# The convolution feed-forward's up product in groups of four tiles, 26 block products each

**Profiler page.** How to read it: one execution, slowest core, us unless ns; L and a number is a source line. 1 busy time by engine, 2 the same in 40 slices (tenths; PEclk the granted TensorE clock), 3 DMA queues, 4 the chain that set the end, 5 groups by cost and what they waited for, 6 DMA issues and landing times.

```text
span 2207.8 us, 34548 instructions
## 1 busy us (share of the span) xinstructions
PE 2176.3 (99%) x11792; PEld 1676.5 (76%) x11792; DVE 1251.6 (57%) x2181; ACT 541.1 (25%) x1150; POOL 1075.9 (49%) x1188
## 2 busy tenths in 40 slices
PE   9999999999999999999999999999999999999996
PEld 6676787777777777777776767777777777777775
DVE  4844675333677666661267447643336776666523
ACT  2453353111131111100135534521111411111002
POOL 4121136576646666633342111466767376665251
PEclk9999999999999999999999999999999999999998
DMA  6222114222132222122142222122221322221211
GB/s 227 96 82 68 43 65 145 77 68 85 58 128 77 76 76 76 70 75 78 39 148 93 64 69 100 65 98 72 86 77 58 111 80 83 83 77 72 79 65 50
DMA packets 53577, 184.36 MB, mean 84 GB/s; under 512 B 7426, under 2 KB 28930, under 8 KB 40002
## 3 DMA queue, kind: packets, MB, share of 16 engines
q1 hardware_dynamic: 53152, 181.31, 23.9%
q10 hardware_dynamic: 290, 1.29, 0.1%
HBM read 173.39 MB, written 9.18 MB: 83 GB/s over the span
## 4 chain that ended last, share of the span: by engine, by line
PE 92%; DVE 5%; ACT 2%; issue 1%; DMA 0%; ACTq 0%; SPq 0%; DVEq 0%
PE ps L1353 26%; PE ps L1235 23%; PE ps L1395 17%; PE ps L951 5%; PE ps L1022 3%; PE ps L985 2%; PE ps L974 2%; PE ps L1561 1%; PE ps L1173 1%; PE ps L1425 1%; PE ps L1006 1%; PE ps L1151 1%; PE ps L994 1%; PE ps L1547 1%; PE ps L1074 1%; PE ps L1037 1%
## 5 line engine op out<-in xcount | busy, mean ns | idle before, releaser
L1353 PE MATMUL ps<-lq,mreg 128*128 128x288 f32 x1008 | 251.3, 406 | 0.0
L1749 ACT ACTIVATE r<-ps 128x288 f32<-128x288 f32 (+8 forms) x266 | 114.3, 434 | 492.3 <-PE ps L1235 255.8
L1353 PEld LDWEIGHTS ps<-lq,mreg 128*128 128x128 f32 x1008 | 191.5, 190 | 52.9
L1353 PE MATMUL ps<-xT,wring 128*128 128x288 f32 x672 | 169.8, 406 | 0.0
L1353 PEld LDWEIGHTS ps<-xT,wring 128*128 128x128 f32 x672 | 127.7, 190 | 35.3
L1235 PE MATMUL ps<-r,kbuf 128*128 128x288 f32 x576 | 143.6, 406 | 0.0
L2113 ACT ACTIVATE r<-r 128x592 f32<-128x592 f32 x44 | 30.7, 697 | 424.8 <-DVE r L2818 424.8
L1235 PEld LDWEIGHTS ps<-r,kbuf 128*128 128x128 f32 x576 | 109.4, 190 | 30.2
L3008 POOL TENSOR_TENSOR kbuf<-o_mla 128x288 f32<-128x288 f32 x42 | 33.3, 793 | 199.8 <-DVE o_mla L2782 149.0
L1235 PE MATMUL ps<-xT,wring 128*128 128x288 f32 x512 | 129.6, 406 | 0.0
L1235 PEld LDWEIGHTS ps<-xT,wring 128*128 128x128 f32 x512 | 97.1, 190 | 27.6 <-issue 0.9
(11 more groups left out here) (499 smaller groups left out, 4843.6 us busy)
## 6 DMA issues: line engine op xcount, KB each, us to landing
wring<-w_stream SPq DMA_DIRECT2D x98, 1024.0 KB, 4.8
side<-w_stream SPq DMA_DIRECT2D x18, 704.0 KB, 4.3
r<-pages_in SPq DMA_DIRECT2D x80, 128.0 KB, 2.3
vbuf<-w_stream SPq DMA_DIRECT2D x12, 512.0 KB, 3.1
r<-w_stream SPq DMA_DIRECT2D x12, 512.0 KB, 3.6
wring<-w_stream SPq DMA_DIRECT2D x8, 704.0 KB, 4.0
r<-w_stream SPq DMA_DIRECT2D x6, 704.0 KB, 4.0
mreg<-pages_in SPq DMA_DIRECT2D x32, 128.0 KB, 2.0
```

Of the source, the lines that this page charges most:

```text
L1353: mm = pe.matmul(up_sum[name], ws[:, k * P:(k + 1) * P], xs[:, k, :], start=(k == 0), stop=(k == HK - 1))
L1749: return act.activation(out, in_, func, **more)
```

**Old kernel.**

- time, median of 3 runs: 2209.62 us (2208.88 to 2210.0)
- span of the profiled execution: 2207.8 us
- TensorE busy: 2176.3 us, 99%
- VectorE busy: 1251.6 us, 57%
- ScalarE busy: 541.1 us, 25%
- GpSimd busy: 1075.9 us, 49%
- chain that ended last: TensorE 92%, VectorE 5%, ScalarE 2%; the line of `up_product`, L1353, alone 26%

**Task.**

```python
def conv_ffn(x, buf, w_up, conv_w, conv_b, w_down):
    T = x.shape[1]
    up = x @ w_up                       # 1024 -> 2 * 2816
    ext = jnp.concatenate([buf, up], axis=1)
    h = conv_b + sum(ext[:, j:j + T] * conv_w[j] for j in range(CONV_W))   # width 3
    g, u = jnp.split(h, 2, axis=-1)
    return (jax.nn.silu(g) * u) @ w_down, ext[:, -(CONV_W - 1):]

x = layer_norm(DN_ALPHA * x + m, p['ln1_g'], p['ln1_b'])
f, new_conv = conv_ffn(x, conv_buf, ...)
x = layer_norm(DN_ALPHA * x + f, p['ln2_g'], p['ln2_b'])
```

**Patch.** Four tiles at a time, 26 products.

Ten groups of two pairs take the place of twenty of the seven-product pairs in each layer; the first pair stays classic and the last pair keeps its seven products (`up_last`). A group is a 4x4x2 block product: four blocks of 256 input features, four tiles of 128 output features, two halves of the tokens, with 26 products of two matmuls each. GpSimd makes 28 sums of weight blocks a group (256 columns each, `up_sums`). VectorE makes 18 sums of token blocks once a layer (576 columns each). ScalarE takes nine products out of PSUM for each group, VectorE makes the sums of products. ScalarE scales the convolution's taps and adds the bias, VectorE adds the scaled taps; ScalarE, and no longer GpSimd, copies the convolution's history and last columns. The weights of two groups are held at once. The loops over pairs are unrolled.

```diff
+N_GROUPS = KF // 2 - 1
+N_PRODUCTS, N_SUMS, N_X_SUMS = 26, 28, 18
+X_BY_POOL = ()
...
 # TensorE
+            def up_group(l, g):
+                raw, s, xu, xc = raw_units(g), gr_s, gr_xu, gr_xc
+                def part(at, w, x, start, stop):
+                    for k in range(2):
+                        mm = pe.matmul(piece(at), w[:, k * P:(k + 1) * P], x[:, k, :], start=(start and k == 0),
+                                       stop=(stop and k == 1))
+                    mm.then_inc(gr_summed.sem, 1)
...
+                if g:
+                    pe.wait_ge(*gr_added.at(l, added(g - 1, "e8a")))
+                pe.wait_ge(*gr_weights.at(l, sums(g, 0)))
...
+                x_wait(g, 1)
+                part(0, s[0], xc[1], True, False)
...
+                pe.wait_ge(*gr_kept.at(l, kept(g, "e22")))
+                pe.wait_ge(*gr_weights.at(l, sums(g, 8)))
+                x_wait(g, 9)
+                part(1, s[8], xc[9], True, True)
...
-                up_quad(l, 0, 1, True)
-                with pe.Fori(1, KF // 2) as i:
-                    for u in range(2):
-                        up_quad(l, i, u)
+                for g in range(N_GROUPS):
+                    up_group(l, g)
+                up_last(l)
...
 # ScalarE
+                def conv_h0(g, m):
...
+                    copy(conv_h[m][:, 0:CX - 2], conv_x[m][:, 0:CX - 2], ACT.Identity,
+                         bias=vec_at(V_CB, m, g), scale=vec_at(V_CW, m, g)).then_inc(gr_kept.sem, 1)
+                def conv_t1(g, m):
...
+                    copy(gr_tmp[m % 2], conv_x[m][:, 1:CX - 1], scale=vec_at(V_CW + 2 * KF, m, g)
+                         ).then_inc(gr_kept.sem, 1)
+                def conv_t2(g, m):
...
+                    act.wait_ge(*gr_added.at(l, added(g, f"a1{m}")))
+                    copy(gr_tmp[m % 2], conv_x[m][:, 2:CX], scale=vec_at(V_CW + 4 * KF, m, g)
+                         ).then_inc(gr_kept.sem, 1)
...
 # VectorE
-                        dve.tensor_scalar(out, src[:, 0:CX - 2], scalar(col), scalar(V_CB + x * KF + u),
-                                          ALU.mult, ALU.add).then_inc(conv_step.sem, 1)
...
-                        dve.scalar_tensor_tensor(out=out, in0=src[:, 1:CX - 1], scalar=scalar(col + 2 * KF),
-                                                 in1=out, op0=ALU.mult, op1=ALU.add).then_inc(conv_step.sem, 1)
...
-                        dve.scalar_tensor_tensor(out=out, in0=src[:, 2:CX], scalar=scalar(col + 4 * KF),
-                                                 in1=out, op0=ALU.mult, op1=ALU.add).then_inc(conv_done.sem, 1)
...
+                dve.tensor_tensor(xc[0], xu[1][1], xu[1][2], ALU.add).then_inc(gr_x_dve.sem, 1)
...
+                dve.tensor_tensor(xc[17], xu[1][2], xu[0][2], ALU.subtract).then_inc(gr_x_dve.sem, 1)
+                def unit_add(g, i, m, a, b, op):
...
+                    if i == 0:
+                        ins = dve.tensor_tensor(conv_x[m][:, 2:2 + HALF], a, b, op)
+                    else:
+                        dve.tensor_tensor(conv_x[m][:, 2 + HALF:CX_P], a[:, 0:SEQ - HALF], b[:, 0:SEQ - HALF], op)
+                        ins = dve.tensor_tensor(samples(conv_x[m]), new(a), new(b), op)
+                    ins.then_inc(gr_added.sem, 1)
+                def conv_a1(g, m):
...
+                        dve.wait_ge(*gr_kept.at(l, kept(g, f"t1{m}")))
+                        out = conv_h[m][:, 0:CX - 2]
+                        dve.tensor_tensor(out, out, gr_tmp[m % 2], ALU.add).then_inc(gr_added.sem, 1)
...
+                def up_frame(f):
+                    b, val = f - 1, gr_val
...
+                    if 0 <= b < N_GROUPS:
+                        dve.wait_ge(*gr_kept.at(l, kept(b, "e21")))
+                        dve.wait_ge(*gr_added.at(l, added(b, "c03a")))
+                        dve.wait_ge(*gr_summed.at(l, made(b, 25)))
+                        dve.tensor_tensor(val[4], piece(7), val[1], ALU.add).then_inc(gr_added.sem, 1)
...
+                    if 0 <= b < N_GROUPS:
+                        dve.wait_ge(*gr_added.at(l, added(b, "e16a")))
+                        dve.tensor_tensor(val[5], val[5], val[4], ALU.add).then_inc(gr_added.sem, 1)
+                    conv_a1(b, 0)
...
 # GpSimd
+            def up_sums(l, g):
+                raw, s, xu, xc = raw_units(g), gr_s, gr_xu, gr_xc
+                for ready in raw_ready(l, g):
+                    pool.wait_ge(*ready)
...
+                pool.tensor_tensor(s[0], raw[0][0], raw[0][1], ALU.add).then_inc(gr_weights.sem, 1)
+                if g:
+                    pool.wait_ge(*gr_summed.at(l, made(g - 1, 13)))
...
+                pool.tensor_tensor(s[1], raw[2][0], raw[2][3], ALU.subtract).then_inc(gr_weights.sem, 1)
...
+                pool.tensor_tensor(s[16], raw[1][2], s[13], ALU.subtract).then_inc(gr_weights.sem, 1)
...
+                for g in range(N_GROUPS):
+                    up_sums(l, g)
+                last_sums(l)
```

More of the change, by code:

```diff
@@ L199, with exists, counts, kept @@
 (D_11A, D_11, D_12A, D_12B, D_22A, D_U2, D_12, D_U3, D_22, D_21A, D_21, N_D) = tuple(range(1, 12)) + (11,)
+N_GROUPS = KF // 2 - 1
+N_PRODUCTS, N_SUMS, N_X_SUMS = 26, 28, 18
+X_BY_POOL = ()
+KEPT = (("e21", 1), ("h01", 1), ("t11", 1), ("last0", 1), ("e22", 0), ("h02", 1), ("t20", 1), ("h03", 1),
+        ("t21", 1), ("last1", 1), ("e20", 0), ("t12", 1), ("silu0", 1), ("t13", 1), ("e19", 0), ("t22", 1),
+        ("t23", 1), ("silu1", 1), ("e18", 0), ("e24", 0), ("e17", 0), ("e23", 0), ("e25", 0), ("h00", 0),
+        ("t10", 0),)
+ADDED = (("c11b", 1), ("e16a", 1), ("c12b", 1), ("c02c", 1), ("e8b", 1), ("a10", 1), ("c03b", 1), ("c13b", 1),
[5 rows of a table added]
+def exists(name, g):
+    if 0 <= g < N_GROUPS:
+        return True
+    if name[0] in "ce":
+        return False
+    pair = int(name[-1]) // (1 if name[:-1] in ("last", "silu", "mul") else 2)
+    return (g, pair) in ((-1, 1), (N_GROUPS, 0))
+def counts(steps):
+    at = {}
+    for f in range(N_GROUPS + 2):
+        for name, back in steps:
+            if exists(name, f - back):
+                at[f - back, name] = len(at) + 1
+    return at
+KEPT_AT, ADDED_AT = counts(KEPT), counts(ADDED)
+UNIT_DONE = [["c00c", "c01d", "c02c", "c03b"],
+             ["c10b", "c11b", "c12b", "c13b"]]
+LAST_SIDE, LAST_ADDED = 4, "c13b"
+HISTORY_AT = {at: n + 1 for n, at in enumerate(at for at in KEPT_AT if at[1][:2] == "h0")}
+def kept(g, name):
+    return KEPT_AT[g, name]
+def added(g, name):
+    return ADDED_AT[g, name]
+def made(g, k):
+    return N_PRODUCTS * g + k + 1
+def sums(g, k):
+    return N_SUMS * g + k + 1
 class Signal:
@@ L375, in build, with raw_units @@
                                         for i in range(4)]
-        up_v = [kbuf[:, u * HALF:(u + 1) * HALF] for u in range(2)]
+        UNIT = 2 * P
+        gr_s = [mreg[:, i * UNIT:(i + 1) * UNIT] for i in range(18)]
+        gr_xu = [[xT[:, 2 * q:2 * q + 2, i * HALF:(i + 1) * HALF] for q in range(4)] for i in range(2)]
+        gr_xc = [ap.rearrange("p (k t) -> p k t", k=2) for ap in (
+            own_lev[:, 2 * T:3 * T],
+            side[:, 0 * T:1 * T],
+            own_lev[:, 3 * T:4 * T],
+            side[:, 1 * T:2 * T],
+            side[:, 2 * T:3 * T],
+            side[:, 3 * T:4 * T],
+            lq[:, 0 * T:1 * T],
+            lq[:, 1 * T:2 * T],
+            lq[:, 2 * T:3 * T],
+            lq[:, 4 * T:5 * T],
+            lq[:, 3 * T:4 * T],
+            lq[:, 5 * T:6 * T],
+            own_lev[:, 4 * T:5 * T],
+            lq[:, 6 * T:7 * T],
+            own_lev[:, 5 * T:6 * T],
+            lq[:, 7 * T:8 * T],
+            own_lev[:, 0 * T:1 * T],
+            own_lev[:, 1 * T:2 * T])]
+        gr_tmp = [o_mla_flat[:, x * (CX - 2):(x + 1) * (CX - 2)] for x in range(2)]
+        RAW_SIDE = 4 * T
+        RAW_CUT = 7 * UNIT
+        raw_tail = r2[:, 8 * CX + 4 * HALF:8 * CX + 4 * HALF + UNIT]
+        gr_val = [r2[:, 8 * CX + i * HALF:8 * CX + (i + 1) * HALF] for i in range(4)]
+        gr_val += [o_mla_flat[:, 2 * (CX - 2) + i * HALF:2 * (CX - 2) + (i + 1) * HALF] for i in range(3)]
+        gr_val += [vbuf[:, 2 * KF * 34 + i * HALF:2 * KF * 34 + (i + 1) * HALF] for i in range(3)]
+        def raw_units(g):
+            if g % 2:
+                pairs = [[ap[:, o:o + UNIT] for o in range(0, LOAD, UNIT)] for ap in (kbuf, w_slot[0])]
+            else:
+                pairs = [[w_slot[1][:, o:o + UNIT] for o in range(0, LOAD, UNIT)],
+                         [side[:, RAW_SIDE + o:RAW_SIDE + o + UNIT] for o in range(0, RAW_CUT, UNIT)] + [raw_tail]]
+            return [[pairs[m // 2][4 * (m % 2) + q] for m in range(4)] for q in range(4)]
         out_t = [ap.rearrange("p (k t) -> p k t", k=HK) for ap in (
@@ L654, in taken_at, with raw_ready, x_sum_at, piece @@
             return (tile_act if CONSUMER[tile] == "act" else tile_dve).at(l, taken(tile))
+        def raw_ready(l, g):
+            if g % 2:
```

(242 more changed lines are left out.)

700 lines of the change are left out of this document (485 added, 215 removed), and 5 rows, old and new, of the table ADDED.

**Forecast.** TensorE bounded the old kernel; after the change VectorE and GpSimd, taking turns at SBUF operands, would set 31 us a group. 2209.6 + 79 (groups) + 7 (token sums) = 2295.6 us; forecast 2295, between 2200 and 2355.

**Outcome.** The kernel now needs 5.3% more time.

The changed kernel takes 2325.72 us (2324.76 to 2326.27, 4 runs) against 2209.25 us of the kernel before, measured beside it: 116.5 us slower, ratio 1.053, 95% interval 1.0515 to 1.0545. The span of the profiled execution is 2324.3 us.

The account below looks back on a forecast made before the run.

Parts of the forecast that it names:

- TensorE's saving: Up products: 104 passes (25.1 us) a group replace 112 (27.05 us), removing 38.6 us of TensorE time over twenty groups.
- The pace of a group: Up groups: VectorE and GpSimd alternate over 18,528 columns, 29.5 us plus 1.5 for waits; 3.95 us more a group, 79 in twenty.
- The start of a layer: Before the first products: 18 token sums, 10,368 columns against 4,608, cost 7.8 us more a layer; 7 counted in all.
- The sum: Whole kernel: 2209.6 us plus 79 for the groups and 7 for the token sums gives 2295.6 us.
- The other side: Up groups: 256-column adds slip between VectorE's PSUM additions, TensorE sets the pace, 38.6 us return, about 2180 us; faster 0.17.

**Why the prediction was right, and where its sum was not.**

The forecast was 2295 us between 2200 and 2355, slower with a chance of 0.80; the changed kernel took 2325.7 us against 2209.3, 116.5 us slower.

The main cause is that VectorE and GpSimd take turns at instructions that read two operands from SBUF. With GpSimd's 28 weight sums of each group taken away and all else left, VectorE's busy time for a group fell from 30.8 to 20.8 us, a group from 30.96 to 25.22 us, and the kernel from 2325.7 to 2206.9 us. The ten microseconds a group are VectorE waiting inside its own instructions: beside GpSimd's adds of 256 columns, 288 columns from SBUF take up to 0.98 us instead of 0.45, and 64 columns up to 0.74 instead of 0.22. The Trainium skill, page "SBUF — State Buffer", section "Who interferes with whom", says that a VectorE instruction with two SBUF inputs contends with a GpSimd instruction that reads SBUF, and that a VectorE instruction with at most one SBUF input, outside the modes that use both ports, does not. The trace agrees: the sum with one operand in PSUM keeps 0.445 us beside the same adds. The same page, section "SBUF: two separate sides", says that whichever of the two starts first has the shared ports for the whole instruction. The measured wait, 0.53 us beside an add that takes 0.72 us next to a sum on PSUM, is less than the whole add.

- **TensorE's saving.** The forecast said that 52 matmuls in place of 56 bring 27.05 us for two pairs down to 25.1 us a group. Right: without GpSimd's sums TensorE is full and a group takes 25.22 us, against 2 x 13.58 = 27.16 us before. In the changed kernel it is hidden under VectorE's 30.96 us.
- **The pace of a group.** The forecast counted 18,528 columns that the two engines read in turn, at 1.59 ns a column 29.5 us, and added 1.5 us for waits between engines: 31 us. Measured were 30.96 us a group in the first layer and 31.3 in the second. That VectorE would set the pace by taking turns was right; that the size came out so closely was luck, as two terms were off in opposite ways. VectorE was busy for 99.5% and waited for no other engine. From start to start its instructions without a PSUM operand took 25.5 us of a group and not 29.5, as the turns do not fill the time: GpSimd also adds while VectorE works on PSUM operands, and stands idle at times for TensorE to release a buffer. The 15 sums with an operand in PSUM, which the forecast did not count, took 5.5 us. With the eight additions of scaled taps (4,736 columns) taken off VectorE and GpSimd's work left as it was, a group took 26.04 us and the kernel 2221.5 us. The same count gives 21.9 us for the 13,800 columns left, which is under TensorE's 25.2 us.
- **The start of a layer.** The forecast put 7 us on the 18 token sums in both layers together. That term was mis-sized: the first group ended 11.7 us later in the first layer and 11.5 us in the second, and with the sums taken away the kernel was 23.6 us faster. Here too GpSimd was adding: a token sum of 576 columns took 0.75 us at first and 1.1 to 1.3 us once the weight sums ran beside it.
- **The last group.** This step was missing. The change moves the four token sums of the last pair, 1,152 columns each, from VectorE at the start of the layer's up product to GpSimd during the last group. The forecast took these 4,608 columns off VectorE and charged them nowhere. In the last group VectorE's 288 columns take 2.5 us and TensorE waits 10.0 us at one place, with a lower clock behind it. The last group took 40.1 us, 13.0 us more than two pairs before; with these four sums and the last pair's four weight sums taken away the kernel was 29.5 us faster.
- **The sum.** The forecast's 86 us were 63 for the sixteen middle groups, 15 for the two first groups with the token sums, and 8 for the two last groups. Measured were 64, 23 and 25, with 4 more in the down stages and 1 in the last pairs, some 117 us together. So most of the 30 us beyond the forecast lie in the last groups and at the start of the layers.
- **The other side.** The forecast's way to a gain, about 2180 us, was that GpSimd's adds slip between VectorE's sums on PSUM. They did not fit there: the 15 sums of 0.37 us, from start to start, are 5.5 us a group, against 28 adds of 0.72 us, 20.2 us. Even with no weight sums for the groups made at all the kernel stood at 0.9997 of the time before. The eight middle groups gave back 15.5 us a layer. That was lost again in a last group of 35.7 us (27.2 for two pairs before), in which GpSimd still made the eight sums of the last pair; in the start; and in a down stage some 6.7 us longer a layer, where TensorE waited 4.1 us for VectorE's sum of weights for the down product and ran at a lower clock behind it (0.66 from 952.3 to 960.6 us).

What no run parts is whether the scaling of the taps on ScalarE, by itself, gains or loses; it was not tried alone.

**What to carry to other kernels.**

Before work is moved onto VectorE and GpSimd together, count the columns that both read as two SBUF operands in one period, at the spacing at which the trace shows the two taking turns, and set that sum, not each engine's own busy time, against the engine that bounds. Such a sum is rough: VectorE's sums with an operand in PSUM, 5.5 us of a group here, were not hidden and belong beside it, while its 29.5 us stood against 25.5 measured. A VectorE that looks 99% busy may be waiting inside its instructions: compare the mean duration of one form with the same form where GpSimd is idle. And a single long add on GpSimd beside short instructions of VectorE costs most of its length (2.1 us beside an add of 2.6 us here), so long sums belong where VectorE has nothing urgent.

**What the runs showed of the hardware.**

The wait for a turn goes with the length of the partner's add, not with the waiting instruction's own: 64 and 288 columns of VectorE wait 0.52 and 0.53 us beside an add of 256 columns, and 288 columns wait 2.1 us (2.53 less 0.44) beside one of 1,152, which had started 0.4 us earlier.

TensorE's waits cost it clock as well. In the first layer's eight middle groups, where it waited 31 us in all, its mean granted clock was 0.96, and its busy time for a group's 104 passes was 216.45 / 8 = 27.1 us; without GpSimd's weight sums it did not wait there, its clock was 1.00 and the passes took 25.2 us. Where VectorE sets the pace this is not what bounds a group. It cost time after the wait of 10.0 us in the last group, where four passes took 2.29 us. The Trainium skill, page "TensorE: Matmul & The Clock Gate", Part 1, gives two levels, 1.2 and 2.4 GHz; the trace agrees, 2.29 us against 1.13.
